# A two-layer recurrent decoder step: the RG-LRU convolution on GpSimd instead of TensorE

## The chip, the cores and the metric

One Trainium2 chip, 8 cores, one launch. Every core runs the same program on its own data. The metric is the device time of the slowest core in microseconds (us), the median of the runs. A core has five engines that run side by side and meet only in semaphores: TensorE (PE; PEld is its weight load), VectorE (DVE), ScalarE (ACT), GpSimd (POOL) and SyncE (SP, which here only starts transfers). GpSimd also starts the transfers of the weights. Matmul results are read from PSUM, which GpSimd does not read in this kernel.

## The reference, cut to what matters

Layer 0 has a branch A (RG-LRU). `a_x` and `a_gate` are two 1024-wide slices of the input projection:

```python
a_xc, new_ac = causal_conv(a_x, s_ac, a_conv_w, a_conv_b)      # 4 taps over time, per channel
# rg_lru, in blocks of 128 channels, f32:
r  = sigmoid(xb @ w_r + b_r);  gi = sigmoid(xb @ w_i + b_i)
log_a = -8 * r * softplus(-lam);  a = exp(log_a)
u  = sqrt(-expm1(2 * log_a)) * (gi * a_xc)
h[t] = a[t] * h[t-1] + u[t]                                     # linear recurrence over time
a_out = h * silu(a_gate)
```

with `causal_conv`: `y[t] = b + sum_k w[k] * x[t - 3 + k]`, k = 0 to 3. Beside it stands a branch B (Mamba-2) whose own convolution of 12 blocks has the same form; both go through one output projection, then a gated embedding; then comes layer 1. 8 prompts of 2048 steps and 128 samples of one step share the weights.

## The kernel before, in words

A core takes one prompt and 16 samples. The prompt is cut in two halves of TH = 1024 steps, the passes `ps` = 0 and 1; the samples (16 columns, TH to TH + 16) ride along in pass 0 of layer 0. Channels lie on the 128 partitions, time runs along the free axis.

Each pass goes through stage A (`branch_a`: branch A whole, and projection and convolution of branch B), stage B (`branch_b`), a seam, layer C, a seam. Stage A works on 8 blocks c of 128 channels, with two buffers of each tile (s = c % 2). For a block:

- step "x": TensorE projects (16 matmuls 128x512, `proj_normed`, L745; in pass 0 also 8 of 16 columns for the samples, `proj`, L734), ScalarE copies the result to the bf16 tile `ax` (L1460) behind 3 columns of history, which VectorE writes in step "dg" (L1906, L1908).
- step "cv": VectorE makes four diagonal 128x128 matrices `dgA` from the taps (L1910, in "dg"); TensorE runs 4 shifted matmuls for each 512 columns (L885); ScalarE adds the bias and writes `xc` in f32 (L1473); VectorE rounds it to `xcb` (L1928). The samples' convolution is four small VectorE operations (L1920, L1924).
- step "ri": TensorE multiplies by w_r and w_i (L895), ScalarE takes tanh into `rr` and `gi` (L1482), VectorE forms gi times xc (L1933, signal `d_u` index 0).
- steps "aa", "sq": exponential (L1506), square (L1936), root (L1509), product (L1940, `d_u` index 1), the recurrence as a scan (L1942).
- steps "ag", "mix": gate projection, its SiLU written over `xc` (L1494), product into `mixT` (L1959).

Branch B's 12 blocks pass through "bx" (projection, L745, copy L1437), "bdg" (diagonals, L1889), "bcv" (8 matmuls, L859, SiLU L1448) and, for the samples, "bs" (L1896, L1900).

The order on each engine is written out ahead of time: `a_order` sorts steps by block number plus an offset from the tables `BLOCK_A`, `CONV_B`, `DT_A`. An engine works strictly in that order, so a step that waits holds all behind it. PSUM is handed out in turn as four pairs of banks.

Weights sit in a ring of slots of `wb`. GpSimd issues each load (L2353, `load_weights`) after waiting for the last matmul on what it overwrites. In stage A it issues five of `ab_w_in` after the first four, and then two of `ab_w_out`; it does nothing else in that stage. `ab_out` (L915), the first output projection of stage B, needs `mixT` of all 8 blocks and the first `ab_w_out` weights.

In layer C of pass 0 and the seam before it GpSimd updates the samples' states: four products or sums of 128x512 in f32 for each of 32 units (L2364, L2366, L2369, L2373), 16 of 128x1024 in pass 1 (L2390).

Of the kernel before, what the change touches and what calls it, by code (L numbers as in the profile page):

```python
# [11 lines left out]
TH = 1024  # L12
# [236 lines left out]
def weight_ring(order, size):  # L249
# [140 lines left out]
def write_program(counts):  # L390
# [5 lines left out]
    with ExitStack() as es:  # L396
# [68 lines left out]

        r = Region(mix_at)
# [153 lines left out]
        def end_of(name, phase):  # L620
# [18 lines left out]
        p_ax, p_cv, p_ri, p_ag = (signal(pe, n) for n in ("p_ax", "p_cv", "p_ri", "p_ag"))  # L639
# [10 lines left out]
        a_ax, a_xc, a_ri, a_aa, a_sqrt, a_ag = (signal(act, n) for n in ("a_ax", "a_xc", "a_ri", "a_aa", "a_sqrt", "a_ag"))  # L650
# [7 lines left out]
        l_smp, l_hs = signal(pool, "l_smp"), signal(pool, "l_hs")  # L658
# [1124 lines left out]
        def vector_program():  # L1783
# [831 lines left out]
```

## Time and profile before

| what | value |
|---|---|
| median of 3 runs | 1920.28 us (1916.55 to 2096.85) |
| the profiled execution | 1926.4 us; span of its slowest core, core 1, 1925.4 us |
| spans of the 8 cores | 1898.9 to 1925.4 us; granted TensorE clock 0.925 to 0.935 |
| PE / DVE / ACT / POOL busy, share of the span | 83% / 66% / 60% / 17% |
| stage A, pass 0 and pass 1, from first to last work | about 58 to 215 us and 970 to 1118 us |

Busy time is a mean over stages with different limits, so a change in one stage is read from that stage: a window of it gives each engine's busy time there, the chain of waits says what the end of the stage hung on, and the timeline shows single instructions with their start and duration. A PE instruction's duration overlaps the next one's; the chain counts from one to the next. Durations after L numbers are in ns where the text says mean or min/median/max.

### The profile page before, as it was taken

Reading aid. Unit: us, or ns where it says so; the run is one execution under the profiler, and the core shown is the slowest. Engines: PE = TensorE matmul, PEld = TensorE weight load, DVE = VectorE, ACT = ScalarE, POOL = GpSimd, SP = SyncE. Lnnn points to the kernel's source line nnn. Section 1 sums busy time; section 2 is a strip of 40 time slices with the busy share of each in tenths; the row PEclk is TensorE's granted clock in tenths of the full one; section 3 lists DMA queues with packets and bytes.
Section 4 is the critical chain, followed back from the end, with each engine's and each line's share of the span. In section 5 each row is a group of like instructions: output and inputs, shape, how many; then the busy total and the mean of one; then the engine's idle time right before and its main releaser. Section 6 shows DMA issues by size and latency. Waiting matters only on the chain.

```text
span 1925.4 us, 32145 instructions; the slowest of 8 cores (1898.9 to 1925.4 us)
## 1 busy us (share of the span) xinstructions
PE 1594.8 (83%) x10970; PEld 875.5 (45%) x10970; DVE 1277.7 (66%) x1944; ACT 1160.2 (60%) x1682; POOL 328.8 (17%) x265
## 2 busy tenths in 40 slices
PE   4899798777878898879699988876888889887686
PEld 3444354433445455444434444532554455554344
DVE  3576578646779879755446568844577876787544
ACT  3688657634667647734368847743677665676333
POOL 1000000045656536200000000010211111121000
PEclk9899898898989999979699999989999899999698
DMA  9123730274865667444504161060765567566322
GB/s 192 17 30 47 112 45 1 34 111 91 116 106 88 115 99 115 83 131 72 125 1 66 23 121 23 1 110 1 121 127 107 107 132 133 97 123 144 87 39 90
DMA packets 230868, 162.96 MB, mean 85 GB/s; under 512 B 8547, under 2 KB 222863, under 8 KB 230646
## 3 DMA queue, kind: packets, MB, share of 16 engines
q0 software_dynamic: 114448, 80.26, 31.3%
q1 hardware_dynamic: 116262, 80.66, 15.5%
q8 instruction: 92, 1.51, 0.3%
q14 instruction: 66, 0.54, 0.1%
HBM read 205.65 MB, written 35.82 MB: 125 GB/s over the span
## 4 chain that ended last, share of the span: by engine, by line
PE 56%; DVE 14%; issue 11%; ACT 11%; DMA 5%; POOL 1%; DVEq 1%; SPq 0%; ACTq 0%; POOLq 0%
PE pb L745 19%; PE pb L1046 7%; PE pb L1089 5%; PE pb L915 5%; PE pb L1218 3%; PE pb L993 2%; DVE c_U L2271 2%; PE pb L859 2%; DMA s_S<-sbs 2%; PE pb L885 2%; DMA bss<-s_S 1%; DVE c_B L2210 1%; PE pb L734 1%; DMA wb<-ab_w_out 1%; ACT sq L1360 1%
## 5 line engine op out<-in xcount | busy, mean ns | idle before, releaser
L745 PE MATMUL pb<-xnT,wb 128*128 128x512 bf16 x2432 | 568.9, 390 | 6.8 <-DVE hs_lm L2232 2.7
L745 PEld LDWEIGHTS pb<-xnT,wb 128*128 128x128 bf16 x2432 | 239.1, 100 | 301.5 <-issue 46.3
L1046 PE MATMUL pb<-mixT,wb 128*128 128x512 bf16 x512 | 127.9, 411 | 17.5 <-DVE mixT L2305 8.1
L1218 PE MATMUL pb<-wb,xnT 128*128 128x256 bf16 x1024 | 125.5, 284 | 2.0 <-ACT rstd L1385 2.0
L1089 PE MATMUL pb<-xnT,wb 128*128 128x512 bf16 x512 | 125.2, 389 | 1.6 <-DVE hT L1983 1.6
L915 PE MATMUL pb<-mixT,wb 128*128 128x512 bf16 x512 | 116.9, 386 | 8.5 <-DMA wb<-ab_w_out 7.0
L2353 POOL DMA_DIRECT2D wb<-c_w_in x64 | 57.8, 907 | 365.2 <-PE pb L734 125.8
L1218 PEld LDWEIGHTS pb<-wb,xnT 128*128 128x128 bf16 x1024 | 103.8, 102 | 21.9 <-issue 2.4
L1613 ACT ACTIVATE plesg<-pb 128x512 f32<-128x512 f32 x64 | 38.1, 597 | 103.1 <-PE pb L1089 101.7
L1583 ACT CAST xnT<-hT 128x1024 bf16<-128x1024 f32 x32 | 33.5, 1046 | 105.3 <-DVE hT L1983 105.3
L2093 DVE TENSOR_TENSOR plesg<-plesg,pb 128x512 f32<-128x512 f32 x64 | 44.0, 687 | 78.9 <-ACT plesg L1613 75.5
L1983 DVE TENSOR_TENSOR hT<-hT,pb 128x1024 f32<-128x1024 f32 x32 | 39.1, 1220 | 85.0 <-PE pb L1046 85.0
L2271 DVE SCALAR_TENSOR_TENSOR c_U<-c_U,c_sce,pb 128x128 f32<-128x128 f32 x224 | 77.6, 347 | 23.3
L1046 PEld LDWEIGHTS pb<-mixT,wb 128*128 128x128 bf16 x512 | 52.5, 104 | 88.7 <-issue 40.3
L1747 ACT ACTIVATE c_osq<-pb 128x1024 bf16<-128x1024 f32 x32 | 32.8, 1024 | 95.5 <-PE pb L1268 95.4
L2353 POOL DMA_DIRECT2D wb<-ab_w_in x18 | 15.8, 884 | 419.6 <-PE pb L734 232.2
L2210 DVE TENSOR_TENSOR_SCAN c_B<-onesF,c_g 128x1024 f32<-128x1024 f32 x32 | 73.9, 2309 | 17.8 <-ACT c_g L1682 17.8
L915 PEld LDWEIGHTS pb<-mixT,wb 128*128 128x128 bf16 x512 | 50.1, 99 | 67.6 <-issue 12.9
L773 PE MATMUL pb<-sq,onesB 128*128 128x512 bf16 x64 | 28.8, 458 | 57.8 <-ACT sq L1360 57.5
L1089 PEld LDWEIGHTS pb<-xnT,wb 128*128 128x128 bf16 x512 | 49.9, 99 | 58.4 <-issue 7.5
L2353 POOL DMA_DIRECT2D wb<-ple_gate x8 | 7.2, 904 | 356.6 <-PE pb L993 179.3
L1966 DVE TENSOR_TENSOR hT<-hT,pb 128x1024 f32<-128x1024 f32 x32 | 39.0, 1218 | 43.9 <-PE pb L915 43.7
(344 smaller groups left out, 3604.6 us busy)
## 6 DMA issues: line engine op xcount, KB each, us to landing
wb<-c_w_in POOLq DMA_DIRECT2D x64, 512.0 KB, 9.6
wb<-ab_w_in POOLq DMA_DIRECT2D x18, 1024.0 KB, 12.4
hs_S<-sc SPq DMA_DIRECT2D x32, 512.0 KB, 5.6
cs<-hs_S SPq DMA_DIRECT2D x32, 512.0 KB, 4.1
xin<-xp SPq DMA_DIRECT2D x4, 2048.0 KB, 13.8
wb<-ab_w_out POOLq DMA_DIRECT2D x8, 1024.0 KB, 13.1
wb<-ple_gate POOLq DMA_DIRECT2D x8, 1024.0 KB, 8.7
s_S<-sbs SPq DMA_DIRECT2D x32, 256.0 KB, 4.9
```

What stands on the lines that cost most here:

```text
L745: i = T.matmul(pb[:, 512 * u:512 * u + 512], lhsT=wt[:, kc, fcol:fcol + 128], rhs=xnT[:, kc, 512 * u:512 * u + 512], start=kc == 0, stop=k ...
L859: i = T.matmul(pb[:, t0:t0 + 512], lhsT=dgB[s][:, kk, :], rhs=bx[s][:, t0 + kk:t0 + kk + 512], start=kk == 0, stop=kk == 3)
L915: i = T.matmul(pb[:, t0:t0 + 512], lhsT=w[:, k, (c % 4) * 128:(c % 4) * 128 + 128], rhs=mixT[:, slots[k], t0:t0 + 512], start=k == 0, stop ...
L1046: i = T.matmul(pb[:, 512 * c:512 * c + 512], lhsT=w[:, k, f0:f0 + 128], rhs=mixT[:, slot(k), 512 * u:512 * u + 512], start=k == 0, stop=k ...
L1089: i = T.matmul(pb, lhsT=weight(key)[:, kc, (c % 4) * 128:(c % 4 + 1) * 128], rhs=xnT[:, kc, 512 * u:512 * u + 512], start=kc == 0, stop=kc ...
L1218: i = T.matmul(pb[:, j * 256:(j + 1) * 256], lhsT=xnT[:, kc, t0:t0 + 128], rhs=wv[:, kc, :], start=kc == 0, stop=kc == 7)
L1966: V.tensor_tensor(out=hT[:, c, 0:TH], in0=hT[:, c, 0:TH], in1=pb, op=ALU.add).then_inc(*d_out.up(name, ps, half, c))
L1983: V.tensor_tensor(out=h2, in0=h2, in1=pb.rearrange("p (c t) -> p c t", t=512), op=ALU.add).then_inc(*d_out.up(name, ps, 1, c2, u))
L2093: V.tensor_tensor(out=plesg[c % 2][:], in0=plesg[c % 2][:], in1=pb, op=ALU.mult).then_inc(*d_ple.up(ps, layer, u, c, 0))
L2210: V.tensor_tensor_scan(out=c_B[s][:], data0=onesF[:, 0:1].to_broadcast([128, TH]), data1=c_g[s][:, 0:TH], initial=0.0, op0=ALU.mult, op1=A ...
L2271: V.scalar_tensor_tensor(out=c_U[:, j, :], in0=c_U[:, j - 1, :] if j else Sc[:, h, :], scalar=c_sce[s][:, j:j + 1], in1=pb[:, j * 128:(j + ...
L2353: G.dma_start(out=weight(key), in_=src).then_inc(*w_in[PLACES[done][0]].up(key))
```

## The change

Step "cv" of branch A leaves TensorE and ScalarE. GpSimd reads the bf16 tile `ax` and computes in f32: `xc = x0*w0 + b`, and then three times a product into a scratch tile `cvt` and a sum into `xc`, seven instructions over 1024 columns for each of the 8 blocks of each pass. VectorE's four diagonals of a block go; the memset or copy of the 3 history columns stays. GpSimd starts a block when `ax` and its history are there, and, from the third block on, when `gi` times `xc` and the rounding of two blocks before are done. What waited for the matmuls' end (ScalarE's next `ax`, VectorE's history) now waits for GpSimd's last sum, `l_cv`.

The gate's SiLU goes to `rr`, the root's buffer, not to `xc`; so it waits for `d_u` index 1 (after the root's product) where it waited for index 0. All offsets of the stage are new, and GpSimd gets an order of its own, in which the weight loads stand between blocks.

```diff
 BLOCK_A = {
-    "pe": {"x": 0.8595, "cv": 1.5548, "ri": 1.8069, "ag": 2.658},
+    "pe": {"x": -3.3983, "ri": -1.17, "ag": -0.3376},
...
+LOADS_A = {
+    "pool": {"lx0": 0.7887, "lg0": 3.5853, "lx1": 4.3, "lg1": 5.9},
+}
...
+        r = Region(mix_at + 8 * 2 * NCOL)
+        cvt = r.take("cvt", [128, 4, NCOL // 2])
...
-                    elif st == "cv":
-                        pb = bank.take_pair("Q", "cv", ps, c)
-                        pe.wait_ge(*bank.emptied(0))
-                        pe.wait_ge(*bank.emptied(1))
-                        pe.wait_ge(*d_dg.at(ps, c))
-                        pe.wait_ge(*a_ax.at(ps, c, "end"))
-                        for t0 in (0, 512):
-                            for kk in range(4):
-                                i = T.matmul(pb[:, t0:t0 + 512], lhsT=dgA[s][:, kk, :], rhs=ax[s][:, t0 + kk:t0 + kk + 512], start=kk == 0, stop=kk == 3)
-                        i.then_inc(*p_cv.up(ps, c))
...
                         if c > 1:
-                            act.wait_ge(*p_cv.at(ps, c - 2))
+                            act.wait_ge(*l_cv.at(ps, c - 2))
...
-                        A.activation(out=xc[s][:, 0:TH], in_=pb, func=AF.Identity, bias=vcol("a_conv_b", c), scale=1.0).then_inc(*a_xc.up(ps, c))
...
-                        act.wait_ge(*d_u.at(ps, c, 0))
+                        act.wait_ge(*d_u.at(ps, c, 1))
                         pb = bank.of("a_g", ps, c)
-                        A.activation(out=xc[s][:, 0:TH], in_=pb, func=AF.Silu).then_inc(*a_ag.up(ps, c))
+                        A.activation(out=rr[s][:, 0:TH], in_=pb, func=AF.Silu).then_inc(*a_ag.up(ps, c))
...
-                        for kk in range(4):
-                            V.tensor_scalar(out=dgA[s][:, kk, :], in0=identB[:], scalar1=vcol("a_conv_w", kk * 8 + c), scalar2=None, op0=ALU.mult).then_inc(
-                                *(d_dg.up(ps, c) if kk == 3 else d_dg.up(ps, c, kk)))
...
-                        dve.wait_ge(*a_xc.at(ps, c))
+                        dve.wait_ge(*l_cv.at(ps, c))
                         V.tensor_copy(out=xcb[s][:, 0:n], in_=xc[s][:, 0:n]).then_inc(*d_xcb.up(ps, c))
...
+            def branch_a(ps):
+                for st, c in a_order(ps, "pool"):
+                    if st == "cv":
+                        s = c % 2
+                        pool.wait_ge(*d_vt.at(0))
+                        pool.wait_ge(*a_ax.at(ps, c, 0))
+                        pool.wait_ge(*d_axh.at(ps, c))
+                        if c > 1:
+                            pool.wait_ge(*d_u.at(ps, c - 2, 0))
+                            pool.wait_ge(*d_xcb.at(ps, c - 2))
+                        G.tensor_scalar(out=xc[s][:, 0:TH], in0=ax[s][:, 0:TH], scalar1=vcol("a_conv_w", c), scalar2=vcol("a_conv_b", c), op0=ALU.mult,
+                                        op1=ALU.add).then_inc(*l_cv.up(ps, c, 0))
+                        for kk in range(1, 4):
+                            t = cvt[:, 2 * (kk % 2):2 * (kk % 2) + 2, 0:512]
...
+                            G.tensor_scalar(out=t, in0=ax[s][:, kk:kk + TH].rearrange("p (i t) -> p i t", t=512), scalar1=vcol("a_conv_w", 8 * kk + c), scalar2=None,
+                                            op0=ALU.mult).then_inc(*l_cv.up(ps, c, "t", kk))
+                            pool.wait_ge(*l_cv.at(ps, c, "t", kk))
+                            x2 = xc[s][:, 0:TH].rearrange("p (i t) -> p i t", t=512)
+                            G.tensor_tensor(out=x2, in0=x2, in1=t, op=ALU.add).then_inc(*(l_cv.up(ps, c) if kk == 3 else l_cv.up(ps, c, kk)))
```

How the queues change shows in two places. The first is GpSimd's queue in stage A of pass 0 behind its first four weight loads. Before, it is only loads:

```order
L2353 DMA wb<-ab_w_in 128x8x512 [waits p_ax]
L2353 DMA wb<-ab_w_in 128x8x512 [waits p_ag]
L2353 DMA wb<-ab_w_in 128x8x512 [waits p_bx]
...
L2353 DMA wb<-ab_w_out 128x8x512
L2353 DMA wb<-ab_w_out 128x8x512 [waits p_ag]
```

Now (from block 4 on; xc_93 and xc_99 are the two buffers):

```order
L2352 TENSOR_SCALAR xc_93<-ax_92,vt 128x1024 [waits a_ax,d_axh,d_u,d_xcb]
L2360 TENSOR_SCALAR cvt<-ax_92,vt 128x2x512 [waits l_cv]
L2364 TENSOR_TENSOR xc_93<-xc_93,cvt 128x1024 [waits l_cv]
...
L2339 DMA wb<-ab_w_in 128x8x512 [waits p_ag]
L2339 DMA wb<-ab_w_in 128x8x512 [waits p_bx]
L2352 TENSOR_SCALAR xc_99<-ax_98,vt 128x1024 [waits a_ax,d_axh,d_u,d_xcb]
...
L2364 TENSOR_TENSOR xc_99<-xc_99,cvt 128x1024 [waits l_cv]
L2339 DMA wb<-ab_w_in 128x8x512 [waits p_bx]
L2339 DMA wb<-ab_w_out 128x8x512
```

The last three rows are the end of the stage: the load of the second half of `b_z` (source `ab_w_in`) and that of the first `ab_w_out` now stand behind the last sum of block 7. One load stands between blocks 1 and 2, two between 4 and 5, one between 5 and 6.

The second place is VectorE's queue in the middle of pass 0. Before, around one rounding (the wait `a_xc` is for ScalarE's bias step):

```order
L1920 TENSOR_SCALAR xc_100<-axsT,vt 128x16 [waits p_ri,d_mix,a_ax]
L1924 SCALAR_TENSOR_TENSOR xc_100<-sacT,vt,xc_100 128x16 [waits d_xcs] x3
L1928 CAST xcb_101<-xc_100 128x1040 [waits d_xcs,a_xc]
```

and now, with what stands ahead and behind (gi_96 is block c - 1, xc_99 block c):

```order
L1919 SCALAR_TENSOR_TENSOR gi_96<-gi_96,xc_93 128x1040 [waits a_ri]
L1922 TENSOR_TENSOR rr_95<-aa_97 128x1040 [waits a_aa]
L1906 TENSOR_SCALAR xc_99<-axsT,vt 128x16 [waits p_ri,a_ax]
L1910 SCALAR_TENSOR_TENSOR xc_99<-sacT,vt,xc_99 128x16 [waits d_xcs] x3
L1914 CAST xcb_100<-xc_99 128x1040 [waits d_xcs,l_cv]
L1895 MEMSET ax_98 128x3
L1926 TENSOR_TENSOR gi_96<-gi_96,rr_95 128x1040 [waits a_sqrt,d_u]
L1928 SCALAR_TENSOR_TENSOR gi_96<-aa_97,gi_96 128x1024 [waits d_u]
```

The rounding of block c (L1914) waits for GpSimd; the product, scan and mix of block c - 1 stand behind it, the product that GpSimd waits for two blocks on (L1919, `d_u` index 0) ahead of it.

## Rows read from the trace of the kernel before

**Rows 1.** Windows of pass 0 and 1: from, to, length, busy of each engine (instructions)

```profile
61.60:203.90 142.30, 139.69 (x884) 65.93 (x885) 89.24 (x248) 121.38 (x177) 3.50 (x4) 0.98 0.23 31
973.10:1105.80 132.70, 132.41 (x660) 59.94 (x661) 67.70 (x138) 110.84 (x121) 3.50 (x4) 0.99 0.20 33
```

**Rows 2.** Chain of waits, pass 0: start, us, what the end hung on

```profile
78.38 1.75 PE pb L885 x8
...
203.92 0.89 POOL wb L2353
204.81 22.56 DMA wb<-ab_w_out
227.61 7.56 PE pb L915 x21
```

**Rows 3.** Timeline of stage A: start, us, engine, line, what

```profile
60.63 0.99 ACT L1460 CAST ax<-pb 128x1024 bf16<-128x1024 f32 x1
...
972.12 1.01 ACT L1460 CAST ax<-pb 128x1024 bf16<-128x1024 f32 x1 [6.16 <-PE pb L745]
...
1105.84 0.87 POOL L2353 DMA_DIRECT2D wb<-ab_w_in  x1 [15.73 <-PE pb L745]
...
1125.46 2.75 PE L915 MATMUL pb<-mixT,wb 128*128 128x512 bf16 x12 [0.90 <-ACT sz L1555]
```

**Rows 4.** The same two windows, instructions that touch dgA only

```profile
61.60:203.90 142.30, 16.83 (x64) 6.25 (x64) 5.63 (x31) 0.98 0.23 31
973.10:1105.80 132.70, 16.10 (x64) 6.30 (x64) 4.95 (x27) 0.99 0.20 33
```

**Rows 5.** By tile xc: count, ns min/median/max, first and last start

```profile
L1473 ACT ACTIVATE xc<-pb,vt x16: 1096/1098/1140, 65.9 to 1095.1; 128x1024 f32<-128x1024 f32 x16
```

**Rows 6.** GpSimd's sums and products by tile, whole span, ns min/median/max

```profile
L2364 POOL TENSOR_TENSOR s_S<-s_S,s_dx x32: 1028/1061/2982, 408.5 to 786.7; 128x512 f32<-128x512 f32 x32
L2369 POOL TENSOR_TENSOR s_S<-s_S,s_xB x32: 1261/1530/3211, 410.7 to 788.9; 128x512 f32<-128x512 f32 x32
...
L2390 POOL TENSOR_TENSOR hs_S<-hs_S,hs_eg x16: 1890/2049/3876, 1375.2 to 1776.6; 128x1024 f32<-128x1024 f32 x16
```

**Rows 7.** Timeline of GpSimd at the start

```profile
0.57 0.10 POOL L391 MEMSET const-bfloat16-1.0<- 128x1 bf16 x1
...
1.06 0.20 POOL L2334 MEMSET onesF<- 128x128 f32 x1 [0.36 <-POOLq L391]
1.41 0.29 POOL L2336 TENSOR_SCALAR_AFFINE_SELECT identF<-onesF 128x128 f32<-128x128 f32 x1
```

**Rows 8.** Timeline of VectorE and GpSimd in layer C, pass 0

```profile
497.81 2.28 DVE L2210 TENSOR_TENSOR_SCAN c_B<-onesF,c_g 128x1024 f32<-128x1024 f32 x1
498.14 2.79 POOL L2364 TENSOR_TENSOR s_S<-s_S,s_dx 128x512 f32<-128x512 f32 x1 [5.97 <-DMA s_S<-sbs]
500.90 1.03 POOL L2366 TENSOR_TENSOR s_xB<-s_Bb,s_dx 128x512 f32<-128x512 f32 x1
502.07 1.26 POOL L2369 TENSOR_TENSOR s_S<-s_S,s_xB 128x512 f32<-128x512 f32 x1
...
523.61 2.28 DVE L2210 TENSOR_TENSOR_SCAN c_B<-onesF,c_g 128x1024 f32<-128x1024 f32 x1
523.75 3.20 POOL L2373 TENSOR_TENSOR s_SC<-s_S,s_Cb 128x512 f32<-128x512 f32 x1
526.00 0.98 DVE L2217 COPY c_mid<-c_B 128x8 f32<-128x8 f32 x1
```

**Rows 9.** VectorE's groups, window 61.6 to 203.9: busy us, mean ns, idle before

```profile
L1942 DVE TENSOR_TENSOR_SCAN gi<-aa,gi 128x1024 f32<-128x1024 f32 x7 | 16.0, 2292 | 0.7
L1936 DVE TENSOR_TENSOR rr<-aa 128x1040 f32<-128x1040 f32 x8 | 9.9, 1242 | 16.1 <-ACT aa L1506 16.1
...
L1889 DVE TENSOR_SCALAR dgB<-identB,vt 128x128 bf16<-128x128 bf16 x44 | 8.5, 258 | 0.0
L1900 DVE SCALAR_TENSOR_TENSOR bcs<-sbcT,vt,bcs 128x16 f32<-128x16 f32 x33 | 7.7, 234 | 3.9 <-DVE bcs L1900 0.5 <-DVE bcs L1896 0.3
...
L1928 DVE CAST xcb<-xc 128x1040 bf16<-128x1040 f32 x8 | 5.6, 702 | 14.6 <-ACT xc L1473 14.5 <-DVE xc L1924 0.2
```

More of the change, by code:

```diff
@@ L269 @@
 BLOCK_A = {
[3 rows of a table removed]
+    "pe": {"x": -3.3983, "ri": -1.17, "ag": -0.3376},
+    "act": {"x": -4.3413, "ri": -2.1532, "aa": -2.0945, "sq": -1.643, "ag": -1.2853},
+    "dve": {"dg": -4.7382, "cv": -2.7845, "ri": -2.2824, "aa": -2.2014, "sq": -1.6448, "mix": -1.5514},
+    "pool": {"cv": -1.1954},
 }
 CONV_B = {
-    "pe": {"bx": 1.555, "bcv": 2.5553},
-    "act": {"bx": 1.3544, "bs": 1.9919, "bcv": 2.3385},
-    "dve": {"bdg": -1.1164, "bs": -0.9602},
+    "pe": {"bx": -1.5049, "bcv": -0.641},
+    "act": {"bx": -2.469, "bcv": -1.5886, "bs": -1.5352},
+    "dve": {"bdg": -3.2, "bs": -2.5371},
 }
 DT_A = {
-    "pe": {"dt": 6.7728, "dts": 12.5248},
-    "act": {"dt": 6.6215, "dts": 14.7476},
-    "dve": {"dt": 4.0852, "da": 6.5099},
+    "pe": {"dt": -1.5038, "dts": 16.1797},
+    "act": {"dt": 0.0589, "dts": 13.6665},
+    "dve": {"dt": -3.6915, "da": 8.9963},
+}
+LOADS_A = {
+    "pool": {"lx0": 0.7887, "lg0": 3.5853, "lx1": 4.3, "lg1": 5.9},
 }
@@ L289, in a_order @@
     out = [(c + at, st, c) for c in range(8) for st, at in BLOCK_A[engine].items()]
-    out += [(0.70 * k + at, st, k) for k in range(12) for st, at in CONV_B[engine].items() if ps == 0 or st != "bs"]
-    out += [(at, st, 0) for st, at in DT_A[engine].items() if ps == 0 or st != "dts"]
+    out += [(0.70 * k + at, st, k) for k in range(12) for st, at in CONV_B.get(engine, {}).items() if ps == 0 or st != "bs"]
+    out += [(at, st, 0) for st, at in DT_A.get(engine, {}).items() if ps == 0 or st != "dts"]
+    out += [(at, st, 0) for st, at in LOADS_A.get(engine, {}).items()]
     return [(st, i) for _, st, i in sorted(out)]
@@ L477, in write_program @@
         r = Region(scratch)
-        ax, dgA, xc, xcb, rr, gi, aa = ([] for _ in range(7))
+        ax, xc, xcb, rr, gi, aa = ([] for _ in range(6))
         for i in range(2):
             ax.append(r.take(f"ax{i}", [128, 3 + TH], BF16))
-            dgA.append(r.take(f"dgA{i}", [128, 4, 128], BF16))
             xc.append(r.take(f"xc{i}", [128, NCOL]))
@@ L638, in write_program @@
         p_ini, p_x, p_nrm, p_y = (signal(pe, n) for n in ("p_ini", "p_x", "p_nrm", "p_y"))
-        p_ax, p_cv, p_ri, p_ag = (signal(pe, n) for n in ("p_ax", "p_cv", "p_ri", "p_ag"))
+        p_ax, p_ri, p_ag = (signal(pe, n) for n in ("p_ax", "p_ri", "p_ag"))
         p_dt, p_bx, p_bcv, p_xt, p_dec, p_seg = (signal(pe, n) for n in ("p_dt", "p_bx", "p_bcv", "p_xt", "p_dec", "p_seg"))
@@ L1498, in branch_a @@
                             pb = bank.of("a_gs", c)
-                            A.activation(out=xc[s][:, TH:TH + NS], in_=pb[:, 0:NS], func=AF.Silu).then_inc(*a_ag.up("s", c))
+                            A.activation(out=rr[s][:, TH:TH + NS], in_=pb[:, 0:NS], func=AF.Silu).then_inc(*a_ag.up("s", c))
                             bank.empty(act, "a_gs", c)
@@ L1903, in branch_a @@
                         if c > 1:
-                            dve.wait_ge(*p_cv.at(ps, c - 2))
+                            dve.wait_ge(*l_cv.at(ps, c - 2))
                         if ps == 0:
@@ L2398, in pool_program @@
+            for ps in range(2):
+                load_weights(WPOS[("ple_g", 3, 0)] if ps else -1)
+                branch_a(ps)
+                load_weights(WPOS[("ple_g", 1, 1)] if ps else WPOS[("ab_out", 1, 0)])
+                enter(pool, ("b", ps))
+                layer_c(ps)
             load_weights(len(WEIGHTS))
```

104 lines of the change are left out of this document (49 added, 55 removed), and 2 rows, old and new, of the table BLOCK_A.

## The prediction, on record before the changed kernel ran

> **What bounds the kernel now.** I read the page's shares first (TensorE 83% busy, GpSimd 17%), then windows of stage A, since nothing outside it is edited. From the first `ax` copy to the load that waits for the last projection, TensorE is busy 139.7 of 142.3 us in pass 0 and 132.4 of 132.7 us in pass 1, at a granted clock of 0.98 and 0.99 [rows 1]. The chain of waits runs over TensorE's own instructions there, the convolution's eight matmuls among them, 1.75 us each time [rows 2]. VectorE is busy 89.2 and 67.7 us of these windows, ScalarE 121.4 and 110.8, GpSimd 3.5 [rows 1]. So TensorE is the bound of the stage, and GpSimd seems free.
>
> The window's end matters in its own right. In pass 0 the load that waits for the last branch B projection is issued at 203.92, the first `ab_w_out` load behind it takes 22.56 us to land, and only then, at 227.61, does stage B's output projection begin [rows 2]. In pass 1 the load goes out at 1105.84 and the projection begins at 1125.46, 19.6 us later, behind ScalarE [rows 3]. In the changed kernel these loads stand behind GpSimd's block 7. So what I predict is T7, the time at which block 7 of the convolution is done, against 203.9 and 1105.8.
>
> **What is removed.** Of TensorE, 8 matmuls for each of 16 blocks, 16 x 1.75 = 28 us by the chain's step [rows 2]; the durations of 64 of them add up to 16.8 us [rows 4], but they overlap. Of ScalarE, 16 x 1.10 = 17.6 us [rows 5]. Of VectorE, 5.6 and 5.0 us of diagonals [rows 4]. Only TensorE's is on the path; taken alone the removal is worth 14 us a pass. The SiLU's new target and its later wait cost nothing where the root's product is done before the gate is wanted, which holds while blocks come slower than now.
>
> **What is added, alone.** A block is 4 products of one tensor and 3 sums of two, 1024 columns each.
> A sum: the 128x512 sum takes 1.26 us undisturbed (the minimum). The product with a broadcast operand takes 1.03 at 512 columns and 1.89 at 1024, so 0.17 of it is fixed; 2 x (1.26 - 0.17) + 0.17 = 2.35 us [rows 6].
> A one-tensor product has no row. From below: a memset of 128 columns takes 0.20 and one of 1 column 0.10, which scales to 0.9 us at 1024 for writing alone; with rounding in the rows, 1.0. From above: the one-input select takes 0.29 at 128 columns [rows 7], which scales to 1.7 us; the broadcast product of two inputs takes 1.9 [rows 6]. I take 1.3, the middle of the one-input bounds.
> Each sum waits for a semaphore of the product before it; such a step costs 0.14 us (500.90 + 1.03 to 502.07) [rows 8]: 0.5 us a block with the scratch's waits.
> A block alone is then 4 x 1.3 + 3 x 2.35 + 0.5 = 12.8 us, 11.6 to 14.4 by the bounds; eight make 102 us, 93 to 115.
> The Trainium skill (GPSIMD Engine Reference, 4.1) states that on GpSimd one-input operations run "roughly line-rate". By that, with the page's 1.2 GHz and the fixed 0.17 us, the estimate for a product would be about 1.0 us, the block 11.6, and the sum below 19 us less over both passes.
>
> **What it shares with VectorE.** This decides. GpSimd's product at 498.14 took 2.79 us where 1.03 is normal: VectorE's scan held from 497.81 to 500.09, and the product ended 0.84 us after it. At 523.75 a 1.26 us product took 3.20, the scan ending at 525.89. Then, the other way round, a VectorE copy of 8 columns, begun at 526.00, took 0.98 us, until that product ended at 526.95 [rows 8]. So the two engines do not overlap: one waits for the whole instruction of the other, less about 0.14 us. VectorE's instructions in stage A are of these kinds, two-tensor operations (L1942, L1936), casts and scalings of one tensor from SBUF (L1928, L1889) and small ones [rows 9]; memsets, 1 us in all, I leave out.
>
> So GpSimd's block lasts its own 12.8 us and all that VectorE does meanwhile. The order lets GpSimd run without a pause: what block c waits for, the gi product of block c - 2, stands ahead of VectorE's wait for block c - 1. While GpSimd is at block c VectorE does the rounding and gi product of c - 1, the scan and mix of c - 2, and branch B's small work.
>
> Pass 0: VectorE's window less diagonals is 89.2 - 5.6 = 83.6 us [rows 1, 4]. The window holds 7 scans and 8 squares [rows 9]; by T7 the new order needs 6 and 7, but more of branch B's. I take off 6 us for 0.14 on some 43 long instructions, 4 for the memsets and that missing scan, and 4 for small ones that fall into GpSimd's semaphore gaps: 70 us. GpSimd also issues four loads, 3.5 us [rows 1]. The first `ax` copy ends at 61.6 [rows 3]. T7 = 61.6 + 102 + 3.5 + 70 = 237, against 203.9: 33 us later.
> Pass 1: 67.7 - 5.0 = 62.7 [rows 1, 4], less 6 for the overlap, 2.4 for the extra scan and 2 for gaps (here the samples' small work is absent), gives 52. T7 = 973.1 + 102 + 3.5 + 52 = 1130.6, against 1105.8: 25 us later.
>
> Behind T7, pass 0 has the same 22.56 us landing. Block 7's rounding, gates, exponential, root, scan and mix take some 17 us beside it, hidden. In pass 1, where 19.6 us lay between load and projection, I add 2. ScalarE's 121 and 111 us and TensorE's 126 and 118 then fit inside a window of 175 and 158 us with room, so the removed work pays nothing.
>
> **The loads moved.** The load behind blocks 1 and 2 goes out at about 104 us and is wanted for the projection of block 4. The two behind block 4 feed the gate projection of block 4, which on TensorE stands behind that block's gates and some 9 us of other work. A landing like those seen takes longer than that, so TensorE waits a few us, in a block of 22 us of which it works 15.5. Nothing is paid while GpSimd is the bound.
>
> Sum: 33 + 25 + 2 = 60 us. The profiled execution is 1926.4 us, 0.3% above the median of 1920.28; on the median that is **1980 us**, 3.1% slower. About 2% (38 us) is what a measurement here tells from no change.
>
> Bounds: with products of 1.0 us 19 less, 1961; with 1.7 us and none of the deductions from VectorE's time 26 + 25 more, 2031.
>
> **Rivals.**
> (1) TensorE stays the bound, and the kernel is faster. Its place: GpSimd's block must last at most (142.3 - 14) / 8 = 16.0 us in pass 0 and 14.8 in pass 1. For it: 12.8 us alone is below both. Against it: VectorE's 8.7 and 6.5 us a block would have to cost GpSimd less than 3.2 and 2.0. Its price: -28 us, and back a start of some 2 us a pass, since the first gates now wait for a whole GpSimd block, and 2 us where gate weights are late: 1920 - 28 + 6 = 1898. Below 1882 (faster by 2%) it would need idle time elsewhere in the stage, and windows of 98% and 99.8% busy [rows 1] have none.
> (2) The lock is partial. If only scans and casts hold GpSimd up (16.0 + 5.6 us and their like [rows 9]), or many VectorE instructions fit in gaps, half of 70 and 52 us goes: T7 = 202 and 1105, even with before. Then TensorE and GpSimd are level and the time is 1915 to 1945.
> (3) The turns go wrong. VectorE has (248 - 31) / 8 = 27 instructions a block in pass 0 [rows 1, 4], mostly of 16 columns, and GpSimd seven. If each small one waits out a GpSimd sum of 2.35 us, VectorE falls behind within the block, the gates come late, and GpSimd stands idle for its buffers. 5 us a block in pass 0 and 2 in pass 1 are 56 more: 2036.
>
> **How the numbers follow.** The forecast, GpSimd and VectorE in turn as the bound, 1950 to 2031: 0.70, of which 0.08 lies below 1959. Rival 2: 0.14. Rival 1: 0.08, of which 0.02 below 1882. Rival 3 and beyond: 0.08. That a kernel does not compute the convolution on GpSimd at all is excluded by the order. Faster 0.02, within 2% 0.08 + 0.14 + 0.06 = 0.28, slower 0.62 + 0.08 = 0.70. The range 1930 to 2035 leaves out rival 1, half of rival 2 and most of rival 3, about 0.2; the likeliest case's own range is 1950 to 2031.
>
> **What would show it.** Windows from the first `ax` copy to the load behind block 7: about 175 and 158 us long, with GpSimd near always busy and TensorE some 70%. GpSimd's sums: minimum 2.35 us, median well above 3. Its products: minimum 1.0 to 1.7. VectorE's short instructions of 0.15 to 0.30 us would show means several times that. Stages after it should keep their lengths to a few us. I am wrong if GpSimd shows idle time between blocks (then the dependences bound it), if its sums stay at 2.35 in the mean (no lock), or if a product takes 2 us or more.

## The result: 2008 us, 86 us slower, and the profile after

The changed kernel took 2007.99 us (median of 5 runs, 2002.37 to 2152.4) beside 1921.65 us of the kernel before in the same session: ratio 1.043, interval 1.040 to 1.046. The forecast was 1980 us in a range of 1930 to 2035. So sign and range hold, and the sum is 26 us short: the runs give +86 where the prediction worked out +60. Some executions here are disturbed and several per cent longer; the ratios leave them out and the medians and ranges do not, so go by the ratios, above all for silu_rr in the table below.

The page of after, costliest groups (columns: busy us, mean ns | idle before), and the line on the chain. GpSimd's products and sums fill 291 us that were not there:

```profile
PE 40%; DVE 17%; POOL 14%; issue 13%; DMA 8%; ACT 7%; DVEq 1%; SPq 0%; ACTq 0%; POOLq 0%
...
L2360 POOL TENSOR_SCALAR cvt<-ax,vt 128x1024 f32<-128x1024 bf16 x48 | 162.1, 3377 | 0.0
...
L2364 POOL TENSOR_TENSOR xc<-xc,cvt 128x1024 f32<-128x1024 f32 x48 | 128.9, 2685 | 7.1
```

Windows of after, from the end of the first `ax` copy to block 7's last sum (T7), and to the load behind it, for both passes (columns as in [rows 1]: window, length, busy PE, PEld, DVE, ACT, POOL, granted clock, DMA share, GB/s):

```profile
62.45:246.10 183.65, 136.11 (x796) 60.80 (x797) 149.04 (x223) 110.70 (x166) 162.07 (x60) 0.85 0.18 24
62.45:234.74 172.29, 127.47 (x754) 57.55 (x754) 138.78 (x197) 100.30 (x151) 162.07 (x60) 0.86 0.19 25
1010.94:1184.73 173.79, 132.28 (x591) 55.06 (x590) 100.94 (x119) 105.67 (x116) 160.93 (x60) 0.86 0.16 25
1010.94:1175.83 164.89, 124.44 (x567) 52.04 (x565) 92.39 (x107) 99.57 (x110) 160.92 (x60) 0.87 0.17 26
```

Against [rows 1] the windows grew from 142.3 to 183.7 us and from 132.7 to 173.8: +41.35 and +41.09. That is the whole difference of the two spans (2007.0 - 1925.4 = 81.6); between the windows and behind them the kernel kept its length within 5 us. GpSimd is busy 162 of the 172 us up to T7. TensorE, without 64 matmuls a pass, is busy nearly as long as before: it now has pauses, and its granted clock fell from 0.98 to 0.85. With the same matmuls and hardly a pause it was busy 121.5 us at 0.99 (one_op below). VectorE does less work than before (no diagonals of branch A) and is busy 149 us where it was 89.

GpSimd's timeline of the first block, its loads, and the end of pass 0 (start, us, instruction, [idle before <- releaser]):

```profile
62.71 1.19 POOL L2352 TENSOR_SCALAR xc<-ax,vt 128x1024 f32<-128x1024 bf16 x1 [54.24 <-ACT axsT L1462]
63.89 2.85 POOL L2360 TENSOR_SCALAR cvt<-ax,vt 128x1024 f32<-128x1024 bf16 x1
66.89 2.35 POOL L2364 TENSOR_TENSOR xc<-xc,cvt 128x1024 f32<-128x1024 f32 x1
...
79.86 1.72 POOL L2352 TENSOR_SCALAR xc<-ax,vt 128x1024 f32<-128x1024 bf16 x1
...
169.63 1.84 POOL L2339 DMA_DIRECT2D wb<-ab_w_in  x2 [6.25 <-PE pb L740]
...
232.22 2.52 POOL L2364 TENSOR_TENSOR xc<-xc,cvt 128x1024 f32<-128x1024 f32 x1
246.10 0.96 POOL L2339 DMA_DIRECT2D wb<-ab_w_in  x1 [11.35 <-PE pb L740]
```

The sum takes 2.35 us, as estimated from [rows 6]. The product with one operation takes 2.85 us, not 1.3, while the first product of a block, which also adds the bias and so has two operations, takes 1.19. The undisturbed block is 79.86 - 62.71 = 17.15 us, not 12.8. And the load behind block 7 waited another 11.35 us for TensorE. What TensorE did in them, its timeline:

```profile
237.63 1.01 PE L891 MATMUL pb<-xcb,wr 128*128 128x512 bf16 x2 [1.19 <-DVE xcb L1914]
238.59 1.01 PE L891 MATMUL pb<-xcb,wi 128*128 128x512 bf16 x2
...
239.91 5.46 PE L751 MATMUL pb<-xnT,wb 128*128 128x512 bf16 x16
245.21 0.35 PE L740 MATMUL pb<-xnT,wb 128*128 128x16 bf16 x8
```

In TensorE's order the last projection stands behind block 7's gates (L891), and these wait for T7 and the rounding. The projection itself took 5.46 us. The same one took 3.62 in the kernel before, where TensorE hardly paused ahead of it (its timeline):

```profile
199.58 3.62 PE L745 MATMUL pb<-xnT,wb 128*128 128x512 bf16 x16
```

In pass 1 of after the same wait is 8.90 us.

VectorE's groups of after in the window of pass 0, for [rows 9]:

```profile
L1928 DVE TENSOR_TENSOR_SCAN gi<-aa,gi 128x1024 f32<-128x1024 f32 x7 | 22.3, 3191 | 0.7
L1889 DVE SCALAR_TENSOR_TENSOR bcs<-sbcT,vt,bcs 128x16 f32<-128x16 f32 x33 | 20.8, 630 | 3.5
L1878 DVE TENSOR_SCALAR dgB<-identB,vt 128x128 bf16<-128x128 bf16 x48 | 17.1, 511 | 0.0
...
L1922 DVE TENSOR_TENSOR rr<-aa 128x1040 f32<-128x1040 f32 x8 | 14.2, 1775 | 0.0
```

The scan went from 2292 to 3191 ns, the square from 1242 to 1775, the 16-column taps from 234 to 630. The turns are real, and VectorE pays most of them. GpSimd's products and sums by tile (count, ns min/median/max, first and last start):

```profile
L2360 POOL TENSOR_SCALAR cvt<-ax,vt x48: 2835/2870/4910, 63.9 to 1170.5; 128x1024 f32<-128x1024 bf16 x48
L2364 POOL TENSOR_TENSOR xc<-xc,cvt x48: 2338/2359/4853, 66.9 to 1173.5; 128x1024 f32<-128x1024 f32 x48
```

and, beside its wait for the very first `ax` copy, all that it waited for from 60 to 250 us (us in total, times, longest):

```profile
POOL wb L2339 <- PE pb L740: 17.6, 2, 11.4
```

The prediction expected a median well above 3 us for the sums; it is 2.36, so most sums were not held up at all. GpSimd never waited for VectorE's `gi` product: its two waits, 6.25 and 11.35 us, are for TensorE.

### The profile page after: what moved, and what is told of

The parts are those of the page before. It is cut to its first block, busy times and chain, and to the rows that moved or that the text cites. A ratio compares the mean times of both kernels' runs of the same rounds, so it can differ in the third digit from the quotient of the medians.

```text
span 2007.0 us, 31982 instructions; the slowest of 8 cores (1972.6 to 2007.0 us)
## 1 busy us (share of the span) xinstructions
PE 1595.6 (80%) x10842; PEld 870.9 (43%) x10842; DVE 1360.7 (68%) x1880; ACT 1140.4 (57%) x1663; POOL 643.5 (32%) x377
## 4 chain that ended last, share of the span: by engine, by line
PE 40%; DVE 17%; POOL 14%; issue 13%; DMA 8%; ACT 7%; DVEq 1%; SPq 0%; ACTq 0%; POOLq 0%
PE pb L751 11%; POOL cvt L2360 6%; PE pb L1042 6%; PE pb L911 5%; POOL xc L2364 4%; PE pb L1085 4%; DMA s_S<-sbs 3%; PE pb L1214 3%; DMA wb<-ab_w_out 2%; DVE c_U L2257 2%; PE pb L989 1%; DVE c_B L2196 1%; DVE xnT L1821 1%; DVE hs_lm L2218 1%; DMA bss<-s_S 1%
## 5 line engine op out<-in xcount | busy, mean ns | idle before, releaser
L751 PE MATMUL pb<-xnT,wb 128*128 128x512 bf16 x2432 | 578.3, 394 | 16.9 <-DVE hs_lm L2218 5.0
L2360 POOL TENSOR_SCALAR cvt<-ax,vt 128x1024 f32<-128x1024 bf16 x48 | 162.1, 3377 | 0.0
L2364 POOL TENSOR_TENSOR xc<-xc,cvt 128x1024 f32<-128x1024 f32 x48 | 128.9, 2685 | 7.1
L1085 PE MATMUL pb<-xnT,wb 128*128 128x512 bf16 x512 | 127.4, 394 | 1.6 <-DVE hT L1969 1.6
L1969 DVE TENSOR_TENSOR hT<-hT,pb 128x1024 f32<-128x1024 f32 x32 | 39.1, 1221 | 84.1 <-PE pb L1042 84.1
L2402 POOL TENSOR_TENSOR hs_S<-hs_S,hs_eg 128x1024 f32<-128x1024 f32 x16 | 36.7, 2292 | 125.3 <-DMA hs_S<-sc 82.6
```

Source lines behind the costliest of these rows:

```text
L751: i = T.matmul(pb[:, 512 * u:512 * u + 512], lhsT=wt[:, kc, fcol:fcol + 128], rhs=xnT[:, kc, 512 * u:512 * u + 512], start=kc == 0, stop=k ...
L1085: i = T.matmul(pb, lhsT=weight(key)[:, kc, (c % 4) * 128:(c % 4 + 1) * 128], rhs=xnT[:, kc, 512 * u:512 * u + 512], start=kc == 0, stop=kc ...
L1969: V.tensor_tensor(out=h2, in0=h2, in1=pb.rearrange("p (c t) -> p c t", t=512), op=ALU.add).then_inc(*d_out.up(name, ps, 1, c2, u))
L2360: G.tensor_scalar(out=t, in0=ax[s][:, kk:kk + TH].rearrange("p (i t) -> p i t", t=512), scalar1=vcol("a_conv_w", 8 * kk + c), scalar2=None ...
L2364: G.tensor_tensor(out=x2, in0=x2, in1=t, op=ALU.add).then_inc(*(l_cv.up(ps, c) if kk == 3 else l_cv.up(ps, c, kk)))
```

## The experiments

Twelve kernels ran; each set shared its runs of the kernel before (1919 to 1928 us). Lengths of windows below always go from the end of the first `ax` copy to the start of the load behind the last projection, pass 0 / pass 1. They come from the slowest core of one profiled execution.

| kernel | us | ratio (95%) | windows, us |
|---|---|---|---|
| before | 1920 | 1 | 142.3 / 132.7 |
| after | 2008 | 1.043 (1.040 to 1.046) | 183.7 / 173.8 |
| two_op | 1974 | 1.028 (1.026 to 1.030) | 181.2 / 150.1 |
| three_ops | 1903 | 0.989 (0.986 to 0.992) | 136.6 / 119.6 |
| one_op | 1891 | 0.985 (0.982 to 0.988) | 127.0 / 119.6 |
| no_sums | 2018 | 1.049 (1.046 to 1.052) | 188.1 / 177.8 |
| few_small | 2001 | 1.042 (1.038 to 1.047) | 174.1 / 173.8 |
| silu_xc | 2050 | 1.067 (1.064 to 1.070) | 201.2 in pass 0 |
| silu_rr | 1959 | 1.011 (1.008 to 1.014) | 152.0 / 140.4 |
| order_pe | 1938 | 1.007 (1.005 to 1.010) | 153.4 / 138.1 |
| half_gp | 1954 | 1.015 (1.012 to 1.018) | 167.8 / 134.7 |
| beside | 2045 | 1.065 (1.062 to 1.069) | not clean, see below |
| beside_five | 1983 | 1.031 (1.027 to 1.036) | not clean, see below |

### What a product costs: forms, two_op

The kernel before, with seven forms of GpSimd instruction timed three times at its start:

```diff
+ G.tensor_scalar(out=out1, in0=half[:, 0:TH], scalar1=one, scalar2=None, op0=ALU.mult)
+ G.tensor_scalar(out=out1, in0=half[:, 0:TH], scalar1=one, scalar2=nil, op0=ALU.mult, op1=ALU.add)
... (each also from an odd column in two pieces, and from f32; and the sum)
```

> The kernel before, with 21 GpSimd instructions more between 9 us and about 60 us, where GpSimd is idle and little else reads SBUF on VectorE: three times each of seven forms over 1024 columns: product bf16 to f32 with one operation, flat; the same in two pieces from an odd column; product and sum of a per-partition zero (two operations), flat; the same in two pieces from an odd column; one operation f32 to f32; two operations f32 to f32; f32 sum of two tensors. If the number of operations sets the time, the one-operation forms take 2.85 us and the two-operation forms 1.19 whatever the shape. If the odd column or the two pieces do, both forms in two pieces take 2.85 and both flat ones 1.19. The sum takes 2.35 under both.

Measured, by tile (count, ns min/median/max, first and last start):

```profile
L2366 POOL TENSOR_SCALAR Sc<-Sc,onesF x3: 2838/2914/3082, 8.4 to 40.7; 128x1024 f32<-128x1024 bf16 x3
L2368 POOL TENSOR_SCALAR Sc<-Sc,onesF x3: 2837/2837/2837, 11.5 to 44.0; 128x1024 f32<-128x1024 bf16 x3
L2370 POOL TENSOR_SCALAR Sc<-Sc,onesF,mgt x3: 1188/1188/1189, 14.5 to 47.0; 128x1024 f32<-128x1024 bf16 x3
...
L2374 POOL TENSOR_SCALAR Sc<-Sc,onesF x3: 2837/2839/2841, 17.3 to 49.7; 128x1024 f32<-128x1024 f32 x3
L2376 POOL TENSOR_SCALAR Sc<-Sc,onesF,mgt x3: 1194/1195/1867, 20.3 to 52.7; 128x1024 f32<-128x1024 f32 x3
```

Input type, odd start and pieces change next to nothing. The instruction with one operation takes 2.84 us, the one that also adds a zero 1.19. The Trainium skill (GPSIMD Engine Reference, 4.1) calls one-input operations "roughly line-rate": the form with two operations agrees with it, the one with one operation does not.

two_op is the changed kernel with that form:

```diff
- scalar1=vcol("a_conv_w", 8 * kk + c), scalar2=None, op0=ALU.mult)
+ scalar1=vcol("a_conv_w", 8 * kk + c), scalar2=mgt[:, 127:128], op0=ALU.mult, op1=ALU.add)
```

> The changed kernel with the three one-operation products of each block written as two operations, times the tap and plus a per-partition zero, the form in which the first product took 1.19 us against 2.85. Theory L (GpSimd's own block of 17.3 us drives the stage): the block alone falls to 12.3 us, 80 us less over 16 blocks, of which VectorE's share and TensorE's own limit give some back: 1930 to 1950. Theory O (the order, the late gates and the lower clock drive it): 1990 to 2010. Theory S (the 2.85 us come from the shape, not the operation): 2005 to 2010.

1974 us, 34 better than after and still 2.8% behind before. The windows of two_op:

```profile
61.74:242.89 181.15, 132.40 (x781) 60.23 (x797) 158.69 (x222) 109.23 (x165) 103.43 (x60) 0.86 0.18 24
1008.09:1158.23 150.14, 125.67 (x580) 54.18 (x590) 126.89 (x118) 104.33 (x115) 136.92 (x60) 0.91 0.18 29
```

and what GpSimd waited for from 60 to 250 us (us in total, times, longest; 3.6 us of the first row lie behind the window):

```profile
POOL wb L2339 <- PE pb L740: 56.6, 5, 24.0
...
POOL xc L2353 <- DVE gi L1919: 20.4, 3, 10.4
```

Nearly all that the windows gained is in pass 1 (173.8 to 150.1); another 7.5 us of the two spans' 34 lie behind the last window, where both kernels do the same and cores of one execution differ by as much as 6.6 us (after, 818.3 to 824.9). In pass 0, which alone has the samples' small instructions, GpSimd's busy time fell by a third and the window by only 2.5 us. VectorE is busy 159 of 181 us there. GpSimd stands idle 20.4 us for its `gi` product, 29.0 for TensorE at loads between blocks, and 24.0 for TensorE behind block 7. This looks like rival 3, which would bind only once GpSimd's block is short; but no run took the small instructions out of two_op, so it is argued and not shown. The cheaper product does not keep all that it saves either. A block's own time is 4 x 1.19 + 3 x 2.34 = 11.8 us, 94.2 for eight; beyond that GpSimd lost some 6 us in pass 0 and 38 in pass 1 (after: 24 and 22), while VectorE was busy 159 and 127 us (91 and 69 in one_op). The expectation that a cheaper product brings the kernel to between 1930 and 1950 fell.

### How the time grows with GpSimd's work: one_op, three_ops

Both leave taps out of the convolution: one_op keeps only the first product of each block, three_ops that product, the product of tap 3 and its sum.

```diff
- for kk in range(1, 4):
+ for kk in (3,):        # three_ops; in one_op the loop is gone
```

> The changed kernel with only the first product (tap 0 and bias) left in the convolution; taps 1, 2 and 3 are left out. GpSimd's block is 1.2 us instead of 17.3. TensorE has none of the 128 matmuls of the convolution. If GpSimd's work is the whole loss, what is left is the gain of the removed matmuls, 28 us: 1890 to 1900. If order and SiLU cost 20 us by themselves: 1910 to 1920.

> The changed kernel with three GpSimd operations a block in place of seven: product with bias of tap 0, product of tap 3, one sum (1.19 + 2.85 + 2.36 us alone); taps 1 and 2 are left out. With one operation a block it took 1891, with seven 2008. If the loss begins only where GpSimd's block becomes longer than TensorE's (about 15.5 us), three cost next to nothing: 1891 to 1900. If each GpSimd operation takes its share of VectorE's time and that reaches the end of the stage: a third of 117 us, 1925 to 1935.

Windows of one_op:

```profile
60.61:187.65 127.04, 121.51 (x781) 57.61 (x797) 91.25 (x223) 109.81 (x166) 13.88 (x13) 0.99 0.24 34
954.74:1074.35 119.61, 115.22 (x580) 52.69 (x590) 69.32 (x118) 103.38 (x115) 14.59 (x13) 1.00 0.23 36
```

and of three_ops:

```profile
64.53:201.15 136.62, 124.59 (x796) 58.31 (x797) 114.76 (x222) 108.93 (x165) 58.64 (x29) 0.96 0.21 32
963.11:1082.71 119.60, 115.81 (x591) 52.73 (x590) 85.22 (x118) 103.38 (x115) 63.68 (x28) 1.00 0.24 36
```

One operation a block: 1891 us. The windows are 15.3 and 13.1 us shorter than before, where the prediction priced the removed matmuls at 14 a pass, so order and SiLU leave no visible cost on top. In pass 1 three operations cost nothing that the windows show (119.61 and 119.60) although VectorE was busy 16 us longer with them: it had them to spare. In pass 0 they cost 9.6 us. Seven cost 56.6 and 54.2. So the loss is not proportional: it starts where GpSimd, or VectorE behind it, no longer fits beside TensorE. In pass 0 of three_ops it is not GpSimd's length, which was busy 59 of 137 us.

### Length or exclusion: no_sums, few_small

no_sums puts a one-operation product of the scratch in place of each sum; the sums are left out.

```diff
- G.tensor_tensor(out=x2, in0=x2, in1=t, op=ALU.add)
+ G.tensor_scalar(out=x2, in0=t, scalar1=vcol("a_conv_w", 8 * kk + c), scalar2=None, op0=ALU.mult)
```

> The changed kernel with each of GpSimd's three sums (2.36 us, which hold VectorE off for their whole time) replaced by a one-operation product of the scratch (2.84 us, which should hold VectorE off for about 1 us), so the sums are left out. GpSimd alone is 12 us a pass longer. If the length of GpSimd's instructions sets the time: 2015 to 2035 us. If the exclusion of VectorE by the sums, and the late gates behind it, sets it: 1970 to 1995 in spite of the longer GpSimd block.

```profile
60.95:249.06 188.11, 137.60 (x796) 61.55 (x797) 118.69 (x222) 110.84 (x166) 174.53 (x60) 0.84 0.17 23
1013.16:1190.94 177.78, 134.13 (x591) 55.38 (x590) 91.15 (x119) 105.84 (x116) 164.76 (x61) 0.85 0.15 24
```

VectorE got 30 us back in pass 0 (149 to 119), and the kernel became 10 us slower, not faster. In the changed kernel the length of GpSimd's instructions sets the time, not what VectorE loses. My expectation for the exclusion fell. The edit changes two things, though. GpSimd alone became 12 us a pass longer, and the windows only 4.4 and 4.0: in pass 0 its wait of 6.25 us for TensorE is gone, and in pass 1 it lost less to VectorE (busy 164.8 us, of which 145.8 its own, against 160.9 and 133.8). few_small leaves 60 small VectorE instructions of pass 0 out (three of four taps of the samples' two convolutions):

```diff
- for kk in range(3): V.scalar_tensor_tensor(out=bcs[s][:], ...)
- for kk in range(3): V.scalar_tensor_tensor(out=xc[s][:, sl], ...)
```

> The changed kernel without 60 of VectorE's small instructions of pass 0 (three of the four taps of the samples' convolutions, 24 in branch A and 36 in branch B, are left out); pass 1 is as it was. If GpSimd's own 138 us are the bound and it loses only 24 us to VectorE, pass 0 gains at most 8 us: 2000 to 2008. If small instructions that wait out a GpSimd sum each put VectorE behind, and the gates with it (rival 3), 60 x 1 us of VectorE's waits fall away and the stage ends 15 to 30 us earlier: 1978 to 1993.

2001 us: the window of pass 0 is 9.6 us shorter (183.7 to 174.1), that of pass 1 is not (173.8 both), and the ratio of the whole kernel moved from 1.043 to 1.042 only, inside both intervals. VectorE's busy time fell by 24 us, 0.4 us for each of these instructions of 0.23 us. So these 60 are about a tenth of the loss, and rival 3 is not what the changed kernel hangs on; that GpSimd never waited for its buffers there, as shown above, says the same.

### The SiLU and the order: silu_rr, silu_xc, order_pe

silu_rr is the kernel before with the SiLU in `rr` and in the old order; silu_xc is the changed kernel with the SiLU back in `xc`; order_pe is the changed kernel with the convolution on TensorE.

```diff
- act.wait_ge(*d_u.at(ps, c, 0))                                   # silu_rr; silu_xc the reverse
+ act.wait_ge(*d_u.at(ps, c, 1))
- A.activation(out=xc[s][:, 0:TH], in_=pb, func=AF.Silu)
+ A.activation(out=rr[s][:, 0:TH], in_=pb, func=AF.Silu)
- pool.wait_ge(*d_u.at(ps, c - 2, 0))                              # silu_xc only
+ pool.wait_ge(*d_mix.at(ps, c - 2))
+ "pe": {"x": -3.3983, "cv": -2.7, ...}, "act": {"x": -4.3413, "cv": -3.9, ...}   # order_pe only
```

> The kernel before with only the gate's SiLU moved into the root's buffer, waiting for the root's product, and the old order. If this part costs nothing where blocks come at the old pace: 1915 to 1930. If it is part of the loss, because ScalarE now stands still until VectorE's product and holds the next gates up: 1935 to 1960.

> The changed kernel with the SiLU back in xc (it waits for the gi product only, and GpSimd's block c waits for the mix of block c - 2). If the SiLU's later wait holds ScalarE up in the changed kernel too (13 us in pass 0 of the SiLU-only kernel), this is 15 to 20 us faster than the changed kernel, about 1990. If that wait is free in the new order, the time stays at 2008, or rises to 2015 to 2030 where GpSimd now waits for the mix.

> The changed kernel's order and SiLU into rr, but the convolution of branch A back on TensorE with diagonals, ScalarE's bias copy back, GpSimd with weight loads only. If the whole loss of 86 us comes from GpSimd's instructions (their own length and the turns they force on VectorE), this runs like the kernel before: 1915 to 1925 us. If the new order or the SiLU's buffer costs something by itself, as the SiLU alone did in the old order (1939 us), this is 1935 to 1945.

In the old order the SiLU's later wait costs: 1.1%, windows 9.7 and 7.7 us longer. By tile `rr` of silu_rr in pass 0, who waited for it (us, times), first the SiLU itself and then TensorE behind it:

```profile
  ACT rr L1494: 13.0, 4
  PE pb L901: 3.6, 4
```

In the new order no cost shows: one_op, which has it, is faster by all that the matmuls were priced at. And silu_xc, without it, is 42 us slower than after, beyond the 2015 to 2030 expected for this case. GpSimd now waits in pass 0 for

```profile
POOL xc L2352 <- DVE mixT L1945: 38.8, 6, 8.4
```

So the other buffer is what lets GpSimd run on: price and purpose of a step can turn with the order around it. order_pe is 14 us slower than before. Its two offsets for the convolution are mine and rough, so it does not measure the order's own cost; one_op is the better witness.

### Can a part of it pay: half_gp, and GpSimd beside the old kernel

half_gp: odd blocks on GpSimd with two-operation products, even ones on TensorE, new order.

```diff
+ ON_GPSIMD = (1, 3, 5, 7)
+ elif st == "cv" and c not in ON_GPSIMD:   # TensorE's eight matmuls, ScalarE's copy, VectorE's diagonals
```

> Blocks 1, 3, 5 and 7 of the convolution on GpSimd, with two-operation products (12.3 us a block alone); blocks 0, 2, 4 and 6 on TensorE, in the changed kernel's order. Ends of this scale: 1938 with none on GpSimd in this order, 1974 with all eight. If GpSimd at half the load hides beside TensorE, only the 14 us of removed matmuls are left: 1920 to 1928, level with the kernel before. If the turns cost in proportion: 1950 to 1960.

1954 us. Against order_pe, pass 1 is 3.4 us shorter and pass 0 14.4 us longer. I read it so, and no run separates it: the removed matmuls pay a little where VectorE has room, and the turns take more where the samples' work fills it.

beside and beside_five are the kernel before with seven and five such blocks a pass on a scratch tile that nobody reads, the SiLU and the order as they were.

```diff
+ for c in (0, 1, 2, 4, 5):     # beside: range(7)
+     pool.wait_ge(*a_ax.at(ps, c, 0))
+     ... one product with bias, three products and three sums into cvt
+     if c in (1, 2, 5): load_weights(...)
```

> The kernel before, matmul convolution and order kept, and beside it on GpSimd seven blocks a pass of the same seven instructions as in the change, from the normalized input into scratch, for which nobody waits; the output is the old one. It prices what GpSimd's work alone does to the others. Theory L: VectorE loses a wait of up to 2.3 us at many of its instructions, has some 50 us of slack a pass, and TensorE's chain hangs on it in places: 10 to 40 us, 1930 to 1960. If the engines exclude each other for the whole duration of each instruction (17.3 x 7 = 121 us of GpSimd on 89 and 68 us of VectorE), each pass is 50 to 60 us longer and the time about 2030.

> The kernel before with five convolution blocks a pass (seven operations each) run by GpSimd on a scratch tile that nobody reads, and the weight loads between them close to their old times (in the first such kernel, with seven blocks, TensorE waited 40 us for one load). Nothing waits for GpSimd, so what it costs is VectorE's lost time: about 50 us a pass, 139 of the 142 us of pass 0 and 118 of 133 in pass 1. If a slower VectorE hides behind TensorE: 1920 to 1935. If its delays reach TensorE's chain: 1965 to 1990.

Neither time isolates the contention, 2045 or 1983, since both put weight loads behind blocks: in beside TensorE waited 40.6 us for one load. In beside_five the last two blocks began only behind the fourth load and pushed the last one out. Its GpSimd timeline:

```profile
198.19 0.87 POOL L2356 DMA_DIRECT2D wb<-ab_w_in  x1 [45.32 <-PE pb L737]
199.11 1.79 POOL L2366 TENSOR_SCALAR cvt<-xnT,vt 128x1024 f32<-128x1024 bf16 x1
...
242.87 0.96 POOL L2356 DMA_DIRECT2D wb<-ab_w_in  x1 [0.60 <-POOL cvt L2370]
```

Only the part up to 198.19 is clean. There, with three blocks done, TensorE reached the point that it had reached at 186.25 us before. The stage had begun 2.4 us later (`ax` copy at 63.08 and at 60.63), so three blocks cost it 9.5 us, 3.2 each, with nobody waiting for GpSimd. In that order, that more than eats the 1.75 us of TensorE that a block would save. No version that computes the convolution and beats the kernel before came out of these runs.

## Why the prediction was right in sign and range, and short in the sum

**The bound: right.** GpSimd's block 7 and the loads behind it set the end of both windows. Rival 1 gave its condition as a block of at most 16.0 and 14.8 us with VectorE's share in it. one_op and three_ops agree: with GpSimd busy 7 to 8 us a block in three_ops, pass 1 still runs at TensorE's pace; in pass 1 of two_op, with 17 us (136.9 / 8), it does not. No run lies between.

**Removed work: right.** 14 us a pass were worked out, and one_op's windows are 15.3 and 13.1 shorter.

**The product: wrong, the largest mis-sized term.** I took 1.3 us between 1.0 and 1.7; three of four take 2.85. A block alone is 17.15, not 12.8, and eight blocks 137 us, not 102: +35 a pass. I bounded it by instructions of another kind ([rows 7], a memset and a select) and took the ends for bounds. The true value lay outside them. A product of 2 us or more was one of the prediction's own signs of being wrong, and it came.

**VectorE's share: wrong, by nearly as much the other way.** I held that GpSimd pays in full for all that VectorE does (70 and 52 us). GpSimd was busy 162.07 us up to T7 in pass 0, of which 4.6 are loads and 8 x (1.19 + 3 x 2.84 + 3 x 2.34) = 133.8 its own: 23.7 us lost, and 22.1 in pass 1. The rest fell on VectorE. So rival 2 had the size of this term: half or more of the 70 and 52 us does not reach GpSimd. Its time of 1915 to 1945 did not come, since the product and the wait below are not in it. A small slip beside it: the overlap of about 0.14 us comes out of [rows 8] as 0.19 and 0.20. The timelines of after show why. GpSimd's:

```profile
101.00 1.67 POOL L2352 TENSOR_SCALAR xc<-ax,vt 128x1024 f32<-128x1024 bf16 x1
102.66 4.80 POOL L2360 TENSOR_SCALAR cvt<-ax,vt 128x1024 f32<-128x1024 bf16 x1
107.60 3.41 POOL L2364 TENSOR_TENSOR xc<-xc,cvt 128x1024 f32<-128x1024 f32 x1
```

and VectorE's:

```profile
101.71 3.10 DVE L1928 TENSOR_TENSOR_SCAN gi<-aa,gi 128x1024 f32<-128x1024 f32 x1
104.73 1.02 DVE L1931 TENSOR_TENSOR aa<-aa,sahT 128x16 f32<-128x16 f32 x1
...
106.43 1.22 DVE L1945 TENSOR_TENSOR mixT<-gi,rr 128x1024 bf16<-128x1024 f32 x1
107.56 1.24 DVE L1919 SCALAR_TENSOR_TENSOR gi<-gi,xc 128x1040 f32<-128x1040 f32 x1
108.72 3.40 DVE L1922 TENSOR_TENSOR rr<-aa 128x1040 f32<-128x1040 f32 x1
```

The sum behaves as [rows 8] had it: begun at 107.60, it is 1.06 us longer for the `gi` product that held until 108.80, and then the square waits until the sum ends at 111.01 and ends 1.11 later. The one-operation product does not: begun at 102.66, it waited for the scan that ended at 104.81, held one 16-column instruction up (1.02 us from 104.73, where 0.15 is normal) and then let `mixT` run at its free 1.22 us. The Trainium skill (SBUF — State Buffer, "Who interferes with whom") says that for such VectorE instructions with two inputs in SBUF, whoever starts first has the shared pair for the whole instruction and the other fully blocks. The sum agrees with that; the product of 2.84 us, which leaves VectorE free for some 1.8 of them, does not.

**T7: right by two errors.** 237 was forecast and 234.7 came; in pass 1, counted from the first `ax` copy's end, 157.5 and 164.9. +35 for the products and -46 for VectorE's share, with 6.25 us in which GpSimd waited for TensorE and 1 us more for loads, meet in pass 0; +35, -30 and 1.5 for loads make most of the +7.4 in pass 1. The match of T7 is luck and says nothing for the terms.

**"Nothing is paid while GpSimd is the bound": the step that failed in the sum.** The load behind block 7 waits for a projection that TensorE's order puts behind block 7's gates: 11.35 and 8.90 us, every time GpSimd is the bound (9.1 and 8.6 in no_sums, 9.3 and 8.9 in few_small). I had looked at the weights' loads and counted TensorE's room, 175 us for 126 of work, and not which TensorE work still stood behind T7. Room in the mean is no cover for work whose input comes last. The account: T7, counted from the first `ax` copy's end, -3.2 and +7.4, the waits behind it +20.2, what is left for the rest of the kernel -2.8, together the 21.6 us by which the profiled spans exceed the forecast of 60.

**The SiLU's move costs nothing: right in the changed order, by one_op, and wrong in the old one, by silu_rr.** **Rival 3: not here,** by GpSimd's waits and few_small. Whether it is what holds the cheaper form up in pass 0 of two_op stays open.

**What stays open.** How much of TensorE's lost time is waiting and how much the lower clock that follows it was not separated. Nor was the contention alone priced cleanly over a whole stage, and two_op was not tried with an order and loads fitted to its shorter block.

## What to carry to other kernels

Before work is moved to GpSimd, time the very instruction form on the chip: an estimate from other kinds of instruction was short by a factor of 2.2, its upper bound by 1.7, and adding a zero made the product 2.4 times faster. Count what the moved chain's end releases: the work that stands behind the last block on the next engine was paid here in full, whatever room that engine had in the mean. And when two estimates meet the measured total, check each against its own row before you trust either.

## What the runs showed of the hardware

- GpSimd, 128x1024: a product with one operation 2.84 us, with two 1.19, from bf16 or f32, and from bf16 in one piece or in two from an odd column; a sum of two f32 tensors 2.35.
- In the rows above, a sum held VectorE's square off until it ended (111.01), and a one-operation product of 2.84 us let `mixT` run in its free 1.22. In after GpSimd lost 24 and 22 us a pass to VectorE, and VectorE was busy 149 us in pass 0 where it was 91 in one_op.
- Small VectorE instructions paid most for their size: 16 columns went from 234 to 630 ns in the mean, the scan from 2292 to 3191.
- TensorE with its pauses in after and no_sums was granted 0.84 to 0.87 of full speed in the mean over the windows, time at 1.2 GHz mixed with time at 2.4, and 0.98 to 1.00 with hardly a pause, in before and one_op: 16 matmuls of 128x512 took 5.46 us after a pause and 3.62 in a busy stretch.
